# Six half-blocks of weights kept in dead buffers instead of four

### Which function is being tuned?

```python
h  = concat(meta_tokens, x)                     # 272 positions, 2048 channels
n  = rmsnorm(h, norm_mix_w)
y_ssd = SSD(n @ w_in[...])                      # 4 groups of 8 heads
y_gdn = GDN(n @ w_in[...])                      # 16 heads
m  = sig(g_ssd) * (y_ssd @ w_branch_ssd) + sig(g_gdn) * (y_gdn @ w_branch_gdn)
h += m @ w_out
h += PEER(rmsnorm(h, norm_ffn_w))               # query, top-16 keys, gathered expert rows
out = rmsnorm(h, final_norm_w)
```

### What was edited?

The set of kept halves grows from four to six: the second half of the last GDN branch unit (the first stage behind the SSD groups), and five halves of `out` in place of four. The five lie in a row from the start of the dead raw buffers on, and reach into the dead head buffers. The branch half lies where `branch[:, 1]` and `m_sum` are written later. The other small buffers move up behind the five. All six are loaded at the same place in SyncE's order as the four before.

```diff
-EXTRA = [O_AT // 2 + 2 + n for n in range(4)]
+EXTRA = [S_STARTS[-1] // 2 + 1] + [O_AT // 2 + 2 + n for n in range(5)]
...
-        branch = take(2, KT, OWN, at=head_at)
+        extra = [take(2 * QW, at=raw_at + 2 * QW * n) for n in range(len(EXTRA) - 1)]
+        branch = take(2, KT, OWN)
         m_sum = take(KT, OWN)
+        extra.insert(0, arena[:, top[0] - 2 * KT * OWN:top[0]])
+        assert 2 * KT * OWN == 2 * QW
         o_sq, o_rn = take(KT, OWN), take(KT, OWN)
...
-        extra = [take(2 * QW) for _ in range(2)]
         assert top[0] <= group_at
-        extra += [take(2 * QW, at=raw_at + 2 * QW * n) for n in range(2)]
-        assert top[0] <= head_at
```

### What does the profiler show before the change?

The page is one execution under the profiler, slowest core; times in us unless marked ns, Lnnn a source line. Parts: engine busy times, 40 slices in busy tenths (PEclk is TensorE's granted clock), DMA queues, the critical chain, the costliest instruction groups (busy, mean ns, idle before and its releaser), DMA issues.

```text
span 1049.4 us, 28356 instructions; the slowest of 8 cores (1043.5 to 1049.5 us)
## 1 busy us (share of the span) xinstructions
PE 911.4 (87%) x12369; PEld 608.6 (58%) x12369; DVE 470.8 (45%) x1209; ACT 271.9 (26%) x651; POOL 160.7 (15%) x244
## 2 busy tenths in 40 slices
PE   3999999999999999999999999998676758666665
PEld 2577777777777777777776676767435433222221
DVE  5755555555555555554433342323203365443342
ACT  3523433343334333343202220303101011000001
POOL 1022221111222221111100000000000044232310
PEclk9999999999999999999999999999857655555555
DMA  8998768776687777766789999998999999999997
GB/s 260 324 249 266 218 221 228 236 226 206 205 211 229 228 228 212 246 212 196 231 246 299 333 309 338 326 332 270 334 325 340 297 292 339 341 340 333 344 341 241
DMA packets 69882, 287.33 MB, mean 274 GB/s; under 512 B 8112, under 2 KB 8304, under 8 KB 61568
## 3 DMA queue, kind: packets, MB, share of 16 engines
q1 hardware_dynamic: 59184, 214.46, 64.0%
q0 software_dynamic: 10400, 70.85, 22.0%
q10 hardware_dynamic: 176, 0.23, 0.1%
HBM read 285.15 MB, written 0.36 MB: 272 GB/s over the span
## 4 chain that ended last, share of the span: by engine, by line
PE 67%; DMA 26%; DVE 2%; issue 2%; SPq 1%; ACT 1%; POOL 0%; POOLq 0%; DVEq 0%; ACTq 0%
PE ps_low L470 21%; PE ps_high L470 20%; DMA ring<-up,arena 15%; PE ps_low L539 11%; DMA ring<-w_stream 11%; PE ps_high L477 4%; PE ps_low L477 2%; PE ps_low L880 1%; SPq L449 1%; PE ps_low L567 1%; PE ps_low L641 1%; DVE arena L1454 1%; PE ps_low L648 1%; PE ps_high L539 1%; PE ps_low L679 1%
## 5 line engine op out<-in xcount | busy, mean ns | idle before, releaser
L470 PE MATMUL ps_high<-arena,ring 128*64 128x272 f32 x1728 | 232.9, 396 | 16.7 <-DMA ring<-w_stream 16.7
L470 PE MATMUL ps_low<-arena,ring 128*64 128x272 f32 x1664 | 210.4, 395 | 0.2 <-DMA ring<-w_stream 0.2
L539 PE MATMUL ps_low<-ring,arena 128*32 128x128 f32 (+1 forms) x3968 | 179.9, 306 | 33.4 <-DMA ring<-w_stream 29.2
L539 PEld LDWEIGHTS ps_low<-ring,arena 128*32 128x32 f32 (+1 forms) x3968 | 125.2, 120 | 73.0 <-DMA ring<-w_stream 41.5
L470 PEld LDWEIGHTS ps_high<-arena,ring 128*64 128x64 f32 x1728 | 126.4, 138 | 60.5 <-issue 20.0
L470 PEld LDWEIGHTS ps_low<-arena,ring 128*64 128x64 f32 x1664 | 118.3, 137 | 53.7 <-issue 3.8
L1750 DVE SCALAR_TENSOR_TENSOR arena<-arena,ps_high 128x2048 f32<-128x2048 f32 x32 | 73.2, 2288 | 102.8 <-PE ps_high L873 102.8
L880 PE MATMUL ps_low<-ring,arena 128*32 128x512 f32 x256 | 61.9, 1057 | 56.8 <-DMA ring<-up,arena 51.6
L1272 DVE SCALAR_TENSOR_TENSOR arena<-arena 128x272 f32<-128x272 f32 (+1 forms) x216 | 91.3, 448 | 4.0
L1838 POOL DMA_INDIRECT arena<-down,arena x32 | 30.1, 940 | 410.7 <-DVE arena L1711 324.4
L873 PEld LDWEIGHTS ps_high<-hf_hl,token_of 64*128 64x128 f32 x128 | 36.9, 318 | 63.8 <-issue 38.3
(11 more groups left out here) (282 smaller groups left out, 1048.5 us busy)
## 6 DMA issues: line engine op xcount, KB each, us to landing
ring<-w_stream SPq DMA_DIRECT2D x398, 512.0 KB, 8.4
arena<-gcs_scratch POOLq DMA_DIRECT2D x15, 192.0 KB, 7.2
arena<-xT SPq DMA_DIRECT2D x4, 544.0 KB, 9.0
arena<-w_stream SPq DMA_DIRECT2D x4, 512.0 KB, 8.5
arena<-const SPq DMA_DIRECT2D x1, 878.5 KB, 13.8
arena<-gcs_scratch POOLq DMA_DIRECT2D x1, 512.0 KB, 13.4
arena<-down,arena POOLq DMA_INDIRECT x32, 33.2
ring<-up,arena POOLq DMA_INDIRECT x32, 34.3
```

What stands on the lines that cost most here:

```text
L470: last = mm(out[g, :], lhsT[:, g], rhs, start=start, stop=stop)
L539: last = mm(out[j * width:(j + 1) * width, to:to + cols], tokens, weights_of(half)[:, at:at + cols], start=start, stop=(part == KT - 1 or ...
```

### What were the times without the change?

| what | value |
|---|---|
| median of three runs | 1052.59 us (1051.18 to 1052.67) |
| profiled execution | 1052.12 us, span of its slowest core (core 6) 1049.5 us |
| busy over the span | TensorE 87%, VectorE 45%, ScalarE 26% |
| DMA read and mean rate | 287.33 MB, 274 GB/s |
| chain that ended last | TensorE 67%, DMA 26% |
| DMA share and rate, 740 to 820 us | 1.00, 330 GB/s |
| DMA share and rate, 820 to 840 us | 0.85, 276 GB/s |
| DMA share and rate, 860 to 1000 us | 0.98 to 1.00, 333 to 347 GB/s |

### What was expected?

TensorE bounds the kernel to about 722 us, then the weight transfers; 1.05 MB moved early is 3.1 us at 340 GB/s, counted as 2.6 us: 1052.6 - 2.6 = 1050.0 us, range 1047.9 to 1052.8 us.

### Did it help?

The kernel needs nearly the same time, 0.27% less.

The kernel after takes 1049.88 us (median of 10 runs), the kernel before 1052.53 us (median of 10 runs beside it). The ratio is 0.9973 with a 95% interval of 0.9963 to 0.9983: 0.27% faster by the ratio, 2.65 us by the medians. Runs far above these (up to 1172.82 us) are disturbed and are left out of the ratios and of the mean spans over all runs.

A forecast was written before the change was run, and what follows sets the result against it.

The forecast's parts named there:

- The two stretches: Weight stream: TensorE sets the pace to about 722 us, then the weights do, with TensorE waits of 33.2 and 24.3 us.
- Query, indices and gathers: Behind the weight stream: everything hangs on the DMA and should move up by the same amount, 2.6 us.
- The room: Last dip before the narrow stages, 710 to 730 us: 0.77 and 0.48 MB against 340 GB/s, just enough for 1.05 MB.
- The cut from 3.1 to 2.6 us: Dip before the narrow stages: some is start-up of transfers, not lack of slots, so 2.6 us counted.
- The other side: 570 to 600 us: 3.1 us more backlog could empty the ring, TensorE stalls 3 to 6 us, end near 1055 us; slower 0.09.
- The 21.0 us: Ring loads: one already takes up to 21.0 us to land, before 3.1 us more backlog.

### Why was the prediction right, and where its steps were off?

The prediction was 1050.0 us, faster by 0.25%; the measured time is 1049.88 us, faster by 0.27%.

- **The main cause** is that the two added halves (blocks of 512 KB of weights, loaded into dead buffers from 562 us on) moved in the stretch in which TensorE sets the pace, and no longer behind it. From 566 to 725 us 0.93 MB more moved (326.6 instead of 320.8 GB/s, means of the eight cores, over 159 us). Counted from 555 us, ahead of the early loads, it is 1.00 of the 1.05 MB. These bytes need not be moved behind it, where the transfers run at 329 GB/s with a DMA share of 1.00 and TensorE waits for them; 0.93 to 1.00 MB at that rate is 2.8 to 3.0 us. Measured were 2.65 us by the medians (1.8 to 3.9 us by the interval of the ratio) and 3.5 us, with an error of 0.5 us, on the mean of the cores. It is shown by two runs on either side: with the same six halves kept but two of them loaded at 723 to 728 us the kernel took 1052.39 us, no gain, and with the two loaded early but not used 1052.36 us, no gain and no loss; on the mean of the cores these two runs lie 0.3 and 0.5 us below the kernel before, with errors of 0.4 and 0.9 us.
- **The two stretches were as described.** The prediction let TensorE set the pace up to about 722 us and the weight stream behind it. With only two halves kept the kernel took 3.7 us longer (2.1 to 6.9 us by the interval), where 3.1 us had been worked out for two halves at 340 GB/s, so an early half is worth about what it takes to transfer. The Trainium skill, DMA: Bandwidth & Descriptors, section Bandwidth, gives about 358 GB/s as the share of one core where two share a stack of memory and both stream; the 329 GB/s measured here with a full queue is 8% below that.
- **Query, indices and gathers move up with the stream.** The prediction let everything behind the stream move up by the same amount. This held: the first gather starts 3.1 us earlier and the last one 3.1 us earlier, on the mean of the cores.
- **The room was mis-sized and misplaced.** The prediction put all of the room into the dip from 710 to 730 us and counted it on one core and against 340 GB/s, as 0.77 and 0.48 MB, 1.25 MB in all. 340 GB/s is the rate of one window of 10 us; in the weight-bound stretch the same stream makes 329 GB/s (725 to 820 us, 327 to 330 GB/s on every core). From the rates of the eight cores, 0.55 MB of the gain lies in 710 to 725 us (267 to 304 GB/s), 0.36 MB in 600 to 700 us (325 to 328 GB/s, a stretch that looked full with a share of 0.99) and 0.12 MB in 566 to 600 us; 700 to 710 us gave back 0.07 MB. (The parts make 0.96 MB where the one long window gives 0.93, as each core's rate is rounded to 1 GB/s.) The second half of the dip, 720 to 730 us, for which 0.48 MB had been counted, took 0.01 MB more (306.6 to 308.0 GB/s on the mean of the cores).
- **The cut from 3.1 to 2.6 us is not borne out.** It was made for start-up of transfers in the dip, and no run tested that reason. Nearly all of the 1.05 MB did move early, and the mean of the cores fell by 3.5 us with an error of 0.5 us, which is nearer to the 3.1 us before the cut. The time of the slowest core, 1.8 to 3.9 us, cannot tell the two apart. That the forecast came within 0.2 us owes something to chance: the dip gave less than was counted and the stretch ahead of it made up for that, and the medians give the smallest of three measures of the gain (2.65 us, 2.8 us by the ratio, 3.5 us on the mean of the cores).
- **The other side did not come.** The fear was that two more loads in front, 3.1 us of backlog, would empty the ring between 570 and 600 us and let TensorE stall there. Landing from 560 to 725 us did become slower (core 6: median 9.6 to 12.7 us, longest 14.4 to 17.2 us). The Trainium skill, DMA: Bandwidth & Descriptors, section Queues, rings and completion order, says that each DMA engine takes the descriptors of one queue in ring order; these landing times agree, as the loads put in front delay those behind. But TensorE waited for no weights in that stretch on any core of the kernel after, and was busy for 33.1 of the 34 us from 566 to 600 us in both kernels. The 21.0 us that the prediction named as the longest landing came from the narrow stages, not from here: from 560 to 725 us no load of the kernel before took more than 15.7 us.

What remains open: whether two more halves would still pay. At 329 GB/s the stretch from 566 to 725 us could move 52.3 MB and now moves 51.9, so some 1.2 us is left by this estimate, against 3.7 and 2.65 us for the last two steps; it was not run. The estimate is rough, as 566 to 600 us already moves 335 GB/s.

### What carries over to other kernels?

When a stage bound by an engine is followed by one bound by transfers, the prefetch that paid here is one that moves bytes while the engine sets the pace and the ring has no free slot: its worth is the bytes that it moves into idle transfer time, divided by the rate of the later stage, and which data are kept mattered little. Count the room over the whole stretch up to the change of limits, against the rate that this same stream reaches when it is full, on all cores, and not only in the dip that the eye finds on one. Two cheap tests tell such a gain from its rivals: load the same data late, and load other data early without using them.

### What did the runs show of the hardware that was not expected?

A DMA share near 1.00 does not mean one rate. In the kernel after, core 6 shows 329 GB/s at a share of 1.00 in the weight stream (725 to 820 us), 336 GB/s at 0.99 in the gathers (850 to 1000 us), and 326 GB/s at 1.00 from 566 to 600 us. So the share alone hides a few per cent of room, as from 600 to 700 us, where on the mean of the cores it went from 0.99 to 1.00 and the rate from 325 to 328 GB/s. Why the rates differ at the same share was not looked into.

A wait of TensorE for weights, read on one core of one execution, is no measure of what a small change gains. From 725 to 830 us the weight loads of core 6 waited 33.2 us in the kernel before and 32.6 us in the kernel after, while the core finished 5.7 us earlier; those of core 7 waited 32.1 and 27.0 us, while the core finished 2.7 us later. The mean of the eight cores does follow the gain: 33.5 us before and 30.6 us after, with 32.9 us where two of the six halves were loaded late and 33.6 us where they were loaded early but not used.
